# The last expert's rows: a scatter and a reload, or matmuls into PSUM

## The edit

The last expert's rows go to a buffer of their own, `y_last`. VectorE builds four matrices of ones and zeros, `to_token`, out of the row numbers of the last expert (`row_ix`). The reload of the token tiles now waits for the scatters of the first 31 experts. For each token tile and each half of 512 columns, TensorE adds the tile (times the identity) and `y_last` (times `to_token`) in a PSUM bank, and VectorE reads the statistics and the first factor of the norm from PSUM, in two halves. The last expert's scatter is gone. The paths of the extra pass are kept with the waits they need. The matmuls are plain f32.

```diff
@@ TensorE, behind the last turn and the (unused) extra pass
+            for t in range(TT):
+                pe.wait_ge(acc_in[t], 16)
+                if t == 0:
+                    pe.wait_ge(token_ready, 1)
+                    pe.wait_ge(first.y_copied, E)
+                for h in range(2):
+                    b = bank[2 * END_PAIR[t] + h]
+                    cols = slice(512 * h, 512 * h + 512)
+                    pe.matmul(b[:, :], ident, end_x[t][:, cols], start=True, stop=False)
+                    pe.matmul(b[:, :], to_token[:, t, :], y_last[:, cols], start=False, stop=True).then_inc(end_sum, 1)
@@ ScalarE
-                    act_e.wait_ge(first.scattered, 16 * (E - 1))
-                    y_copy(first, E - 1)
+                    first.wait_lo(act_e, E - 1, CPE - 1)
+                    y_copy(first, E - 1, y_last)
@@ VectorE, behind the last turn
+            dve.wait_ge(gates_out, 16)
+            dve.tensor_copy(gate_w[:, 0, 0:1], row_ix[:, (E - 1) * NB:(E - 1) * NB + 1]).then_inc(token_step, 1)
+            dve.wait_ge(token_step, 1)
+            for t in range(TT):
+                ins = TS(to_token[:, t, :], iota, float(t * P), gate_w[:, 0, 0:1], ALU.add, ALU.is_equal)
+            ins.then_inc(token_ready, 1)
@@ VectorE, the second layer norm
             for t in range(TT):
-                dve.wait_ge(acc_in[t], 16)
+                banks = [bank[2 * END_PAIR[t] + h] for h in range(2)]
                 for h in range(2):
-                    last = dve.bn_stats(stats[:, t, 6 * h:6 * h + 6], end_x[t][:, 512 * h:512 * h + 512])
+                    dve.wait_ge(end_sum, 2 * t + h + 1)
+                    last = dve.bn_stats(stats[:, t, 6 * h:6 * h + 6], banks[h][:, :])
...
-                elinks(STT(ln_t[t][:, :], end_x[t][:, :], mean_var[:, t, 0:1], ln2g[:, :], ALU.subtract, ALU.mult))
+                for h in range(2):
+                    cols = slice(512 * h, 512 * h + 512)
+                    last = STT(ln_t[t][:, cols], banks[h][:, :], mean_var[:, t, 0:1], ln2g[:, cols], ALU.subtract, ALU.mult)
+                elinks(last)
@@ GpSimd, behind the last turn
-            pool.wait_ge(first.y_copied, E)
-            add_rows(first, E, (E - 1) * NB)
-
-            pool.wait_ge(first.scattered, 16 * E)
+            pool.wait_ge(first.scattered, 16 * (E - 1))
             n = pool.value_load(n_extra[0:1, 0:1], min_val=0, max_val=MAX_EXTRA)
             with pool.If(n > 0):
+                pool.wait_ge(first.y_copied, E)
```

More of the change, by code:

```diff
@@ L33 @@
 PADS = P
+END_PAIR = (0, 1, 3, 2)
 UNROLL = 2
@@ L186, in build_kernel @@
         ln2b = at("ln2b", [P, D], F32, D0 + 4096)
+        y_last = at("y_last", [P, D], F32, D0 + 8192)
+        to_token = at("to_token", [P, TT, P], F32, D0 + 16384)
         cst = small("cst", [P, 3 * P + 17], F32)
@@ L292, in build_kernel @@
         end_step, slot_ready, rows_ready = (sem(n) for n in ("end_step", "slot_ready", "rows_ready"))
-        experts_done, end_var, end_std, end_ready = (sem(n) for n in ("experts_done", "end_var", "end_std", "end_ready"))
+        experts_done, end_var, end_std, end_ready, token_step, token_ready, end_sum = (
+            sem(n) for n in ("experts_done", "end_var", "end_std", "end_ready", "token_step", "token_ready", "end_sum"))
         class Stream:
@@ L520, in _ @@
             with sp.If(n > 0):
-                sp.wait_ge(first.scattered, 16 * E)
+                sp.wait_ge(first.y_copied, E)
+                sp.wait_ge(first.scattered, 16 * (E - 1))
                 sp.dma_start(extra_cst[:, :], extra_c).then_inc(extra_in, 16)
@@ L1111, in sigmoid, with y_copy @@
                 A(glu_s[:, :], glu_g[:, :], ACT.Sigmoid, scale=SWIGLU).then_inc(w.sig, 1)
-            def y_copy(w, e):
+            def y_copy(w, e, to=y_sb):
                 act_e.wait_ge(w.gate_in, e * 16 + 16)
                 for b in range(2):
-                    ins = A(y_sb[:, 512 * b:512 * b + 512], bank[4 + b][:, :], ACT.Copy, scale=gate_now[:, 0:1])
+                    ins = A(to[:, 512 * b:512 * b + 512], bank[4 + b][:, :], ACT.Copy, scale=gate_now[:, 0:1])
                 ins.then_inc(w.y_copied, 1)
```

## The computation

```python
def moe(x, w_router, b_router, w_gu, b_gu, w_dn, b_dn):
    ...
    yb = lax.map(expert_block, (xin, block_expert)).reshape(n_blocks * MOE_BLOCK, D)
    y_assign = yb[dest] * sorted_gate[:, None]
    out = jnp.zeros((T, D), x.dtype).at[sorted_tok].add(y_assign)
    return out.reshape(B, S, D)

x = layer_norm(ALPHA * x + m, ln1_g[l], ln1_b[l])
f = moe(x, w_router[l], b_router[l], w_gu[l], b_gu[l], w_dn[l], b_dn[l])
x = layer_norm(ALPHA * x + f, ln2_g[l], ln2_b[l])
```

## The kernel as it stood

| what | value |
|---|---|
| median of three runs | 1649.89 us (1648.37 to 1651.99) |
| the profiled execution, its own time | 1651.25 us |
| its span in the trace | 1649.5 us |
| mean granted TensorE clock | 0.97 |
| PE busy | 1558.4 us (94%) |
| DVE busy | 1331.9 us (81%) |
| ACT busy | 1033.1 us (63%) |
| POOL busy | 422.3 us (26%) |

### Its profile

One profiled execution on the slowest core, in us unless ns is written; L12 is line 12 of the kernel. 1 busy time (PEld: TensorE's weight loads), 2 busy tenths in 40 slices (PEclk: granted clock), 3 DMA queues, 4 the chain that ended last, 5 costly groups with the idle time before them and its releaser, 6 DMA issues.

```text
span 1649.5 us, 22296 instructions
## 1 busy us (share of the span) xinstructions
PE 1558.4 (94%) x7456; PEld 1253.0 (76%) x7456; DVE 1331.9 (81%) x1137; ACT 1033.1 (63%) x899; POOL 422.3 (26%) x318
## 2 busy tenths in 40 slices
PE   7899999999859999999999999999999999999991
PEld 5677666888747888888888888888888888887871
DVE  4653333544649999999999999999999999999994
ACT  4434335322417777777777777777777777777770
POOL 3000000000323432223432223432223432224420
PEclk9999999999769999999999999999999999999995
DMA  7121101235629999999999999999999999999943
GB/s 296 59 74 73 52 27 51 103 112 210 283 87 358 406 394 394 387 386 384 372 370 385 383 388 380 366 378 385 378 386 377 376 376 386 380 386 374 376 128 115
DMA packets 76545, 477.57 MB, mean 290 GB/s; under 512 B 12761, under 2 KB 14249, under 8 KB 23465
## 3 DMA queue, kind: packets, MB, share of 16 engines
q1 hardware_dynamic: 66136, 451.81, 69.9%
q0 software_dynamic: 10368, 25.20, 6.6%
HBM read 463.78 MB, written 24.19 MB: 296 GB/s over the span
## 4 chain that ended last, share of the span: by engine, by line
PE 88%; DVE 6%; ACT 3%; DMA 1%; issue 1%; SPq 0%; POOLq 0%; POOL 0%; ACTq 0%; DVEq 0%
PE bank L794 15%; PE bank L796 14%; PE bank L798 14%; PE bank L808 7%; PE bank L811 7%; PE bank L809 7%; PE bank L549 5%; PE bank L551 5%; PE bank L550 5%; PE bank L554 4%; PE bank L691 1%; PE bank L667 1%; PE bank L783 1%; ACT w_hi L941 1%; DVE scoreT L1266 1%
## 5 line engine op out<-in xcount | busy, mean ns | idle before, releaser
L1377 DVE TENSOR_TENSOR w_lo<-raw,w_hi 128x2048 fp32r<-128x2048 f32 x382 | 860.9, 2286 | 46.2 <-ACT w_hi L1079 46.2
L1079 ACT ACTIVATE w_hi<-raw 128x2048 fp32r<-128x2048 f32 x384 | 731.6, 1913 | 125.1 <-PE bank L798 105.6
L794 PE MATMUL bank<-w_hi,xe_hi 128*128 128x512 f32 x1024 | 412.8, 403 | 1.8 <-DVE w_lo L1377 1.8
L796 PE MATMUL bank<-w_lo,xe_hi 128*128 128x512 f32 x1024 | 400.7, 391 | 0.0
L798 PE MATMUL bank<-w_hi,xe_lo 128*128 128x512 f32 x1024 | 316.6, 390 | 0.0
L1640 POOL COPY six_now<-row_ix 128x1 int32 (+1 forms) x32 | 64.1, 2003 | 675.4 <-ACT y_sb L1117 675.4
L794 PEld LDWEIGHTS bank<-w_hi,xe_hi 128*128 128x128 f32 x1024 | 192.9, 188 | 52.4 <-issue 16.1
L798 PEld LDWEIGHTS bank<-w_hi,xe_lo 128*128 128x128 f32 x1024 | 192.6, 188 | 42.1
L796 PEld LDWEIGHTS bank<-w_lo,xe_hi 128*128 128x128 f32 x1024 | 193.2, 189 | 36.3
L808 PE MATMUL bank<-w_hi,aT_hi 128*128 128x512 f32 x512 | 199.9, 390 | 1.5 <-DVE aT_lo L1464 1.5
L809 PE MATMUL bank<-w_lo,aT_hi 128*128 128x512 f32 x512 | 199.7, 390 | 0.0
(11 more groups left out here) (227 smaller groups left out, 1835.3 us busy)
## 6 DMA issues: line engine op xcount, KB each, us to landing
raw<-in_wexp SPq DMA_DIRECT2D x384, 1024.0 KB, 7.7
raw<-in_wmix SPq DMA_DIRECT2D x29, 1024.0 KB, 4.8
bias_row<-bias_scratch SPq DMA_DIRECT2D x192, 3.0 KB
xT_in<-in_xT SPq DMA_DIRECT2D x4, 512.0 KB, 7.4
x_tok<-in_x SPq DMA_DIRECT2D x1, 2048.0 KB, 7.7
x_scratch<-x SPq DMA_DIRECT2D x4, 512.0 KB, 2.6
end_x<-acc_scratch SPq DMA_DIRECT2D x4, 512.0 KB, 5.2
out<-ln_t SPq DMA_DIRECT2D x4, 512.0 KB, 2.6
```

Source lines behind the costliest of these rows:

```text
L794: pe.matmul(banks[b][:, :], xe_hi[:, k, :], w_hi[s][:, cols[b]], start=half == 1 and k == 0, stop=False)
L796: pe.matmul(banks[b][:, :], xe_hi[:, k, :], w_lo[s][:, cols[b]], start=False, stop=False)
L1079: A(w_hi[j % 4][:, :], raw[j][:, :], ACT.Copy).then_inc(first.hi, 1)
L1377: TTO(w_lo[j % 4][:, :], raw[j][:, :], w_hi[j % 4][:, :].bitcast(F32), ALU.subtract)\
```

## Expected

The prediction took the wait after the last copy, then VectorE's norms, to bound the end: norms ending at 1638.2 against 1646.41 us, 8.2 us less, part of 1 to 2 us returned for the clock; 1642.2 us, 8 in 10 within 1639.8 to 1645.4.

## Measured

Run time stayed within half a per cent, down by 0.48%.

The kernel after took 1642.62 us in the median (1640.13 to 1643.85, 6 runs) against 1649.93 us (1648.37 to 1652.41, 6 runs) of the kernel before. The ratio is 0.9952 with a 95% interval of 0.9939 to 0.9965, that is 5.8 to 10.1 us less.

What follows compares the result with a forecast made beforehand.

Steps and rivals of the forecast that it cites:

- What leaves the path: Between the last expert's copy and the first norm: 12.1 us of waiting for scatter, GpSimd's sequencer and reload would go.
- The early reload is ready: The scatter before the last expert's, started at 1595.64 us, had 16 us to land by 1611.95, so the reload leaves the path.
- The price of a plain f32 matmul: In the closing sum on TensorE: 0.95 us per 512 columns, four per token tile, so 3.8 us a tile.
- VectorE sets the pace: In the closing layer norms, after tile 0: VectorE needs 4.5 us a tile against TensorE's 3.8; norms end at 1638.2 us.
- strongest way to a slower kernel: In the sum, TensorE stays at half clock: 1.9 us a matmul, end near 1654 us; slower by over 0.2% had 0.02.
- The step that missed: the clock: At the sum's start, a low clock (0.68 before the last products) might repeat and give back 1 to 2 us.
- the allowance: A part of the 1 to 2 us for a low clock at the sum's start, put into the forecast.

## Review

### Why the prediction was right

The forecast was 1642.2 us, 7.7 us less than before; measured were 1642.62 us, a ratio of 0.9952. **The main cause is that the adding scatter, GpSimd's sign and the reload, 12.2 us in which TensorE and VectorE did no work, left the chain that ends the kernel, and a sum on an idle TensorE that delays the first norm by some 3.1 us took their place.** From the end of ScalarE's last copy to the end of the span, called the tail here, the trace shows 32.73 us before and 24.29 us after. Two kernels in between, both of which leave the last expert's rows out of the result, split the 8.44 us:

| step | tail us | change us |
|---|---|---|
| kernel before | 32.73 | |
| the last scatter left out, the reload still behind the last copy | 25.57 | -7.16 |
| reload early too, VectorE's products in halves, no sum | 21.09 | -4.48 |
| the sum on TensorE (kernel after) | 24.29 | +3.20 |

Each tail is one trace. The ratios of these kernels to the kernel before, 0.9956, 0.9924 and 0.9952, give the steps the same signs (-7.3, -5.3 and +4.6 us), but each has an interval of 2 to 3 us to either side, so the sizes of the steps rest on the traces.

Point by point:

- **What leaves the path.** The forecast took all 12.1 us between the last copy and the first norm as waiting that goes. The trace of before has 12.20 us (1616.77 to 1628.97). The three parts that the forecast named (6.22, 1.1 and 3.67 us) make 11.0; the other 1.06 us lies between the copy and the start of the scatter, in GpSimd's copy of the row numbers and its issue. With the scatter alone left out, 7.16 us went; with the reload early as well and no sum, 0.12 us were left. Taking the scatter out is not enough once the sum has to be paid: with the sum on TensorE but the reload held until the last copy, the kernel took 1649.12 us, a ratio to before of 0.9992 (0.9982 to 1.0001).
- **The early reload is ready.** The forecast gave the scatter before the last one 16 us to land. In the kernel after that scatter starts at 1594.71 us and the reload, which waits for it, was issued from 1604.45 us on, so the scatter took less than 9.7 us. The reload's bytes moved under the last down projection at 381 GB/s, and TensorE did not wait for it. The Trainium skill, page "DMA: Bandwidth & Descriptors", section "Rules for kernel authors", says that a DMA that reads what an earlier DMA wrote has to wait for the earlier one's semaphore. By that rule the kernel before could not have moved its reload up while the last expert was still added in HBM; no run here tries it without the wait.
- **The price of a plain f32 matmul.** It was sized at 0.95 us for 512 columns out of two records of 256 columns that took 0.54 us; these gave at most 1.08, and 0.95 was chosen below it without a working. It is 0.86 us start to start at a granted clock of 1.00, 1.10 for the first one of the sum. The split products of the experts, 512 columns of fp32r, start 0.23 us apart. The Trainium skill, page "FP8 and Floating Point Precision", section "TensorE Precision Notes", states that true FP32 takes four passes through the array; 0.86 over 0.23 is 3.7, close to four, so the trace agrees. The statistics of tile 0's second half could start 3.84 us behind the copy, against 4.0 forecast, and VectorE stood idle for 0.95 us ahead of it where the forecast had 1.3. With the sixteen matmuls left out the kernel took 1638.50 us (0.9924 of before), and its tail is 3.20 us shorter.
- **VectorE sets the pace.** 4.5 us a tile was forecast; it is 4.47, against 4.34 before; nearly all of the 0.13 is the product in two halves. With each pair of matmuls done twice, TensorE needs 6.9 us a tile, the pace is its own, and the kernel took 1653.40 us, 1.0011 of before (1.0001 to 1.0021), with a tail 10.60 us longer than with each pair once. The forecast's strongest way to a slower kernel, near 1654 us for a clock that stays at half, is the same mechanism; the low clock itself did not come up in the sum of that kernel.
- **The step that missed: the clock.** The forecast took 8.2 us off and put some 0.5 us back, a part of the 1 to 2 us that a low clock at the start of the sum would cost. In the trace the low clock did not come: the granted clock was 1.00 from 1616 to 1618 us, after 1.45 us without a matmul. The kernel with each pair of matmuls done twice shows the same, 1.00. Why it stayed up is open, and luck is not ruled out: ahead of the last down products the trace of the kernel after has a pause of 1.50 us, and there the clock fell to 0.50 (1608 to 1609 us). With the reload held until the last copy, TensorE stood idle for 6.37 us, the sum began at 0.50, and four matmuls took 5.84 us in place of 3.69. By the trace the tail came out 8.44 us shorter, near the 8.2 without the allowance; whether the other five timed runs of the kernel after had the full clock there, their times do not say.

The timed difference of 7.3 us and the 8.44 us of the traces agree within the interval (5.8 to 10.1 us); which of them is nearer is left open. That the time of 1642.62 us came within 0.4 us of the forecast is closer than its terms were: the allowance for the clock and the price of a matmul were both too high.

### What to carry to other kernels

Here the additions of the first 31 experts, which go through HBM as accumulating DMAs while TensorE works on the next expert, stand nowhere in the chain of waits; the last one of the loop is paid in full, with the sign and the reload behind it (12.2 us). Take the last contribution out of it: what comes before can then be reloaded while the last one is still computed, and the last is added on chip by whichever engine is idle. Size the adding engine by tile against the engine that reads it: at 3.44 against 4.47 us only the first tile cost anything, at 6.9 against 4.47 us every tile did.

### What the runs showed of the hardware

- A late start cost TensorE twice. With the reload held until the last copy, 4.9 us of waiting brought 2.15 us more through the lower clock, and the gain of moving the reload up was 7.00 us and not only the 4.9 of the wait.
- The clock differs from one execution to the next at the same place and work. The kernel before and the kernel that only leaves the last scatter out are alike up to the last copy, and neither has the reload in flight there. After the same short pause ahead of the last down products (1.49 us in both), the first ran them at the low clock at the start, 0.43 us apart, and the second had them 0.23 us apart from 1607.39 us on:

```profile
1609.21 0.43 PE bank L809
1609.63 0.43 PE bank L808
1610.49 0.85 PE bank L811 x2
```

```profile
1609.00 0.23 PE bank L808
1609.22 0.23 PE bank L809
1609.45 0.45 PE bank L811 x2
```

  (the chain of the kernel before, then of the one without the last scatter). From the start of the copy of the last activations' high part to the start of the copy of the last results it is 1615.49 - 1607.04 = 8.45 us in the one and 1612.66 - 1605.51 = 7.15 us in the other. So spans of single traces differ by 1.3 us for a reason that is no part of a change, and tails compare better. The Trainium skill, page "TensorE: Matmul & The Clock Gate", section "What's actually happening", says that the number of matmuls at the low clock varies from run to run; these two traces agree.
- GpSimd's way from the last semaphore to the start of the reload is 1.1 to 1.2 us in the three kernels where it lies on the chain (1624.07 to 1625.20 us before), some 0.7 us of it in the load of the register that counts the extra passes. It is small beside a DMA, and it went out of the chain too.
